# Scan outputs and w_out kept on chip across the border between the scan and the last stage of an encoder layer

**Profiler page.** How to read it: one execution, slowest core, us unless ns; L and a number is a source line. 1 busy time by engine, 2 the same in 40 slices (tenths; PEclk the granted TensorE clock), 3 DMA queues, 4 the chain that set the end, 5 groups by cost and what they waited for, 6 DMA issues and landing times. The chain is left out here.

```text
span 938.7 us, 20910 instructions; the slowest of 8 cores (910.4 to 938.7 us)
## 1 busy us (share of the span) xinstructions
PE 737.8 (79%) x8819; PEld 636.6 (68%) x8819; DVE 538.6 (57%) x1074; ACT 400.5 (43%) x815; POOL 250.4 (27%) x149
## 2 busy tenths in 40 slices
PE   0668449899999089979787877884195999999993
PEld 0567448799999055656566766774074999999992
DVE  4895352467756238858878799850467223323335
ACT  3553144434221268747756566441224333423420
POOL 2464520112000201011021212000426643563431
PEclk9899779999999579989968698765587888888997
DMA  6433153122311431030122120001982944654501
GB/s 214 130 112 108 44 155 86 57 91 74 109 37 50 121 92 43 15 91 14 57 69 61 58 59 15 14 15 26 278 280 61 309 136 145 220 173 135 180 1 45
DMA packets 84218, 93.43 MB, mean 100 GB/s; under 512 B 9784, under 2 KB 69755, under 8 KB 84125
## 3 DMA queue, kind: packets, MB, share of 16 engines
q1 hardware_dynamic: 84125, 92.09, 31.6%
HBM read 78.49 MB, written 13.58 MB: 98 GB/s over the span
## 5 line engine op out<-in xcount | busy, mean ns | idle before, releaser
L2215 POOL TENSOR_TENSOR ta_w_lo<-w_raw_in,ta_w_hi 128x2048 fp32r<-128x2048 f32 x22 | 103.3, 4718 | 83.9 <-ACT ta_w_hi L2261 83.9
L545 PE MATMUL fc_a<-h_hi,co_w_hi 128*128 128x390 f32 (+1 forms) x248 | 87.9, 354 | 24.7 <-DVE co_w_lo L935 11.3
L2470 PE MATMUL ta_A<-ta_x_hi,ta_w_hi 128*128 128x256 f32 x352 | 105.2, 299 | 1.4 <-DVE ta_x_lo L2368 1.4
L2470 PE MATMUL ta_A<-ta_x_hi,ta_w_lo 128*128 128x256 f32 x352 | 104.9, 298 | 0.0
L2470 PE MATMUL ta_A<-ta_x_lo,ta_w_hi 128*128 128x256 f32 x352 | 104.9, 298 | 0.0
L545 PE MATMUL fc_a<-h_hi,co_w_lo 128*128 128x390 f32 (+1 forms) x248 | 85.5, 345 | 0.0
L545 PE MATMUL fc_a<-h_lo,co_w_hi 128*128 128x390 f32 (+1 forms) x248 | 85.2, 344 | 0.0
L2470 PEld LDWEIGHTS ta_A<-ta_x_hi,ta_w_hi 128*128 128x128 f32 x352 | 74.2, 211 | 2.7 <-DVE ta_x_lo L2368 1.8
L2470 PEld LDWEIGHTS ta_A<-ta_x_hi,ta_w_lo 128*128 128x128 f32 x352 | 74.3, 211 | 0.8
L2470 PEld LDWEIGHTS ta_A<-ta_x_lo,ta_w_hi 128*128 128x128 f32 x352 | 74.2, 211 | 0.0
L2372 DVE TENSOR_TENSOR ta_w_lo<-ta_raw_out,ta_w_hi 128x2048 fp32r<-128x2048 f32 x11 | 25.2, 2293 | 84.6 <-ACT ta_w_hi L2261 84.6
(11 more groups left out here) (268 smaller groups left out, 1856.9 us busy)
## 6 DMA issues: line engine op xcount, KB each, us to landing
w_raw_in<-in_w_ffn_in SPq DMA_DIRECT2D x22, 1024.0 KB, 10.0
ta_raw_out<-in_w_ffn_out SPq DMA_DIRECT2D x11, 1024.0 KB, 5.0
co_w<-in_w_in SPq DMA_DIRECT2D x13, 512.0 KB, 5.4
sc_x<-scratch_chT SPq DMA_DIRECT2D x22, 256.0 KB
fr_x<-in_x SPq DMA_DIRECT2D x10, 512.0 KB, 3.9
w_raw_in<-in_w_out SPq DMA_DIRECT2D x4, 1024.0 KB, 16.8
sc_UV<-scratch_v SPq DMA_DIRECT2D x22, 128.0 KB, 3.0
scratch_chT<-co_sh SPq DMA_DIRECT2D x4, 576.0 KB, 3.1
```

The source lines that it names most:

```text
L545: last = nc.tensor.matmul(mm[:, group_bank(m, g), 0:cols.stop - cols.start], w[:, m % 2, k, :], x[:, k, cols], start=(j == 0), stop=(j == ...
L2215: nc.gpsimd.tensor_tensor(w_lo[:, i % 2, x, :], raw(i, x), w_hi[:, i % 2, x, :].bitcast(F32), ALU.subtract).then_inc(w_lo_done[x], 1)
L2470: last = nc.tensor.matmul(A[:, f % 4, x * OWN:(x + 1) * OWN], w[:, i % 2, x, (2 * k + q) * P:(2 * k + q + 1) * P], m[:, k, :], start=(j == ...
```

**Old kernel.**

- time, median of 3: 934.88 us
- the profiled execution, and the span of its slowest core (core 0): 940.5 us, 938.7 us
- busy over the span: TensorE, VectorE, ScalarE, GpSimd: 79%, 57%, 43%, 27%
- DMA share, 560 to 640 us (scan) and 651.3 to 680 us: 0.05 and 0.80
- TensorE busy, 651.3 to 680 us and 680 to 721.4 us: 3.77 of 28.70 us and 29.71 of 41.40 us
- TensorE busy and granted clock, 721.4 to 780 us: 58.60 of 58.60 us, 0.84
- the same, 780 to 840 and 840 to 900 us: all of it, 0.88
- first residual (VectorE, L2345) begins: 702.14 us
- low part of 128x2048 weights: VectorE (L2372), GpSimd (L2215), mean: 2293 ns, 4718 ns

**Task.**

```python
def encoder_layer(x, lp, cos, sin):
    proj = x @ lp['w_in']
    y_rwkv = rwkv7_bidir(...)      # ends in:
    #   o = o[0] + flip(o[1])                        two directions of the scan
    #   o = (o - mean) * rsqrt(var + GN_EPS) * gn_g + gn_b    per head of 64
    #   bonus = sum(r * (k0 + k1) * r_k) * v
    #   out = (o + bonus) * (sigmoid(g_lo) @ gate_up)
    y_attn = axial_gqa(...)
    mix = jnp.concatenate([y_rwkv, y_attn], axis=-1) @ lp['w_out']
    x = layer_norm(DEEPNORM_ALPHA * x + mix, lp['ln1_g'], lp['ln1_b'])
    gate, up = jnp.split(x @ lp['w_ffn_in'], 2, axis=-1)
    ffn = (jax.nn.silu(gate) * up) @ lp['w_ffn_out']
    return layer_norm(DEEPNORM_ALPHA * x + ffn, lp['ln2_g'], lp['ln2_b'])
```

**Patch.** The scan outputs stay in the SBUF tile in which the scan makes them. The freed slot of the scan's queue loads w_out, one transfer of 1 MB after each of the four last units, into the place of that unit's gram matrices; values and constants are loaded while the last unit runs. `tail` begins with the attention output and the gate. All passes of the group norm are VectorE's but for the two powers; GpSimd splits only the later pairs of w_ffn_in, and VectorE the first. The low parts of w_out and the passes of the group norm alternate on VectorE. The high and low parts of w_out lie in the second part of the FFN weights' room, so the first pair of w_ffn_in is loaded as soon as two and four blocks of w_out are split, and h and the norm's vectors are loaded behind it.

```diff
 
 
+def raw_pair(q, x):
+
+    return ((3, 0), (1, 2))[q][x]
+
+
...
+
+class Ahead:
+
+
+    def __init__(self, nc, at, sem):
+        own = RING * 2 * RH * P
+        base = at.base + 4 * own
+        self.sc = placed(nc, "w_sc", base, [P, UNITS - OUTER, RW + RH])
+        base += 4 * (UNITS - OUTER) * (RW + RH)
+        self.raw_in = placed(nc, "w_raw_in", at.base, [P, 4, 2 * D])
+        self.v = placed(nc, "ta_v", base, [P, OWN_TILES, RW])
+        self.gn_g = placed(nc, "ta_gn_g", base + 4 * 2 * RW, [P, RW])
+        self.ident = placed(nc, "ta_ident", base + 4 * 3 * RW, [P, P])
+        self.gn_b = placed(nc, "ta_gn_b", base + 4 * (3 * RW + P), [P, RW])
+        self.gate_up = placed(nc, "ta_gate_up", base + 4 * (4 * RW + P), [P, RW])
+        self.w_out_loaded = [sem(f"w_out_loaded{n}") for n in range(WOUT_LOADS)]
+        self.const_loaded = sem("ta_const")
...
         half = lambda c: slice(c * CHUNK, (c + 1) * CHUNK)
@@ -1490,10 +1518,24 @@
                         at = un.tile * P + c * CHUNK
                         sp.dma_start(UV[half(1 - c), un.ring, c, :], d["v"][at:at + CHUNK, :]).then_inc(v_loaded[un.ring], 16)
 
-                def store(un):
-                    sp.wait_ge(out_ok, 2 * (un.o + 1))
-                    evicted(sp, un, "bt")
-                    sp.dma_start(d["scan"][un.s, (un.tile - OWN0) * P:(un.tile - OWN0 + 1) * P, :], out[:, un.o, :]).then_inc(out_stored, 16)
+                def load_w_out(un):
+
+                    sp.wait_ge(emitted, un.o + 1)
+                    k, row = PROJECTED[2 * un.o], raw_row(2 * un.o)
+                    assert row == 2 * un.ring
+                    sp.dma_start(ahead.raw_in[:, row // 2, :].rearrange("p (k c) -> p k c", k=2),
+                                 d["w_out"][k * P:(k + 2) * P, :].rearrange("(k p) c -> p k c", p=P)).then_inc(ahead.w_out_loaded[un.o], 16)
+
+                def load_const(_):
+
+                    taken(sp, units[-1], "bt")
+                    sp.wait_ge(tR_ok, UNITS - OUTER)
+                    sp.wait_ge(rkd_ok, UNITS - OUTER)
+                    for t in range(OWN_TILES):
+                        sp.dma_start(ahead.v[:, t, :], d["v"][(OWN0 + t) * P:(OWN0 + t + 1) * P, :]).then_inc(ahead.const_loaded, 16)
+                    for to, of in ((ahead.gate_up[64:128, :], d["gate_up"]), (ahead.ident[:, :], d["ident"]),
+                                   (ahead.gn_g[:, :], d["gn_g"].partition_broadcast(P)), (ahead.gn_b[:, :], d["gn_b"].partition_broadcast(P))):
+                        sp.dma_start(to, of).then_inc(ahead.const_loaded, 16)
 
...
-                moves += [(un.u + STORE_AT, store, un) for un in units[OUTER:]]
+                moves += [(un.u + STORE_AT, load_w_out, un) for un in units[OUTER:]]
+                moves += [(UNITS - 1 + CONST_AT, load_const, None)]
...
-                sp.wait_ge(out_stored, 16 * (UNITS - OUTER))
+                sp.wait_ge(ahead.const_loaded, 16 * 6)
...
         with nc.Block() as block:
             @block.sync
             def _(sp):
-                for t in range(OWN_TILES):
-                    for z in range(2):
-                        sp.dma_start(sc[:, t, z, :], d["scan"][z, tok(t), :]).then_inc(in_loaded[t], 16)
-                    sp.dma_start(v[:, t, :], d["v"][(OWN0 + t) * P:(OWN0 + t + 1) * P, :]).then_inc(in_loaded[t], 16)
+                sp.dma_start(aT[:, :, :], d["oT"].rearrange("(k p) t -> p k t", p=P)).then_inc(aT_loaded, 16)
                 sp.dma_start(gate[64:128, :], d["lora"][64:128, OWN0 * P:COLS]).then_inc(gate_loaded, 16)
...
-                for to, of in ((gate_up[64:128, :], d["gate_up"]), (ident[:, :], d["ident"]),
-                               (gn_g[:, :], d["gn_g"].partition_broadcast(P)), (gn_b[:, :], d["gn_b"].partition_broadcast(P))):
-                    sp.dma_start(to, of).then_inc(const_loaded, 16)
-                sp.dma_start(aT[:, :, :], d["oT"].rearrange("(k p) t -> p k t", p=P)).then_inc(aT_loaded, 16)
-                rows = KT // WOUT_LOADS
-                for n, k in enumerate(PROJECTED[::rows]):
-                    sp.dma_start(o_raw[:, k * D:(k + rows) * D].rearrange("p (k c) -> p k c", k=rows),
-                                 d["w_out"][k * P:(k + rows) * P, :].rearrange("(k p) c -> p k c", p=P)).then_inc(w_out_loaded[n], 16)
-                sp.dma_start(h[:, :, :], d["h"].rearrange("(t p) c -> p t c", p=P)).then_inc(h_loaded, 16)
-                for x, name in enumerate(("ln1_g", "ln1_b")):
-                    sp.dma_start(norm[:, x, :], d[name].partition_broadcast(P)).then_inc(norm_loaded, 16)
+
+                def load_norms():
+                    sp.dma_start(h[:, :, :], d["h"].rearrange("(t p) c -> p t c", p=P)).then_inc(h_loaded, 16)
+                    for x, name in enumerate(("ln1_g", "ln1_b")):
+                        sp.dma_start(norm[:, x, :], d[name].partition_broadcast(P)).then_inc(norm_loaded, 16)
 
                 view = d["w_ffn_in"].rearrange("(k p) n -> p k n", p=P)
...
@@ -2158,7 +2186,7 @@
                             wait(sp, w_lo_done[x], i)
                         elif i < 2:
 
-                            sp.wait_ge(o_lo_done, KT)
+                            sp.wait_ge(o_lo_done, 4 * i + 2 * x + 2)
                         else:
...
+                        if i == 0 and x == UP:
+                            load_norms()
...
-                def values(t):
-                    pool.wait_ge(centred, t + 1)
-                    nc.gpsimd.tensor_tensor(heads(v[:, t, :]), heads(v[:, t, :]), spread(sc[:, t, 0, RW:RW + RH]), ALU.mult).then_inc(vb_made, 1)
-                    if t == 0:
-                        pool.wait_ge(const_loaded, 64)
-                    pool.wait_ge(vb_made, t + 1)
-                    nc.gpsimd.tensor_tensor(v[:, t, :], v[:, t, :], gn_b[:, :], ALU.add).then_inc(vb_done, 1)
-
...
-                def combine(t):
-                    pool.wait_ge(scaled, t + 1)
-                    o = sc[:, t, 0, 0:RW]
-                    nc.gpsimd.tensor_tensor(o, o, gn_g[:, :], ALU.mult).then_inc(gn_done, 1)
-                    pool.wait_ge(gn_done, t + 1)
-                    pool.wait_ge(vb_done, t + 1)
-                    nc.gpsimd.tensor_tensor(o, o, v[:, t, :], ALU.add).then_inc(o_done, 1)
-
...
-                values(0)
                 root(0)
-                values(1)
                 root(1)
-                combine(0)
-                combine(1)
-                pool.wait_ge(norm_loaded, 32)
                 for t in range(OWN_TILES):
                     layer_root(0, t)
-                for i in range(PAIRS):
+                for i in range(1, PAIRS):
                     lo(i, GATE)
                     lo(i, UP)
...
                 def split(i, x):
                     act.wait_ge(w_loaded[x][i % 2], 16 * (i // 2 + 1))
                     if i < 2:
-                        act.wait_ge(product_done, OWN_TILES)
+                        if i == 1 or x == OUT:
+                            act.wait_ge(product_done, OWN_TILES)
                     else:
...
-                for t in range(OWN_TILES):
-                    squares(t)
+                split_out(0)
+                squares(0)
+                split_out(1)
                 act.wait_ge(aT_loaded, 16)
                 nc.scalar.activation(m_hi[:, ATTENDED:, :], aT[:, :, :], ACT.Copy).then_inc(m_hi_done, 1)
-                for n in range(KT):
+                squares(1)
+                for n in range(2, KT):
                     split_out(n)
...
@@ -2323,13 +2332,20 @@
 
                 def scale(t):
                     dve.wait_ge(rstd_done, t + 1)
-                    o = heads(sc[:, t, 0, 0:RW])
-                    nc.vector.tensor_tensor(o, o, spread(rstd[:, t, :]), ALU.mult).then_inc(scaled, 1)
+                    o = sc(t, 0)[:, 0:RW]
+                    v_done = step.inc(nc.vector.tensor_tensor(heads(v[:, t, :]), heads(v[:, t, :]), spread(sc(t, 0)[:, RW:RW + RH]), ALU.mult))
+                    nc.vector.tensor_tensor(heads(o), heads(o), spread(rstd[:, t, :]), ALU.mult).then_inc(scaled, 1)
+                    dve.wait_ge(step_v, v_done)
+                    v_done = step.inc(nc.vector.tensor_tensor(v[:, t, :], v[:, t, :], gn_b[:, :], ALU.add))
+                    dve.wait_ge(scaled, t + 1)
+                    o_made = step.inc(nc.vector.tensor_tensor(o, o, gn_g[:, :], ALU.mult))
+                    dve.wait_ge(step_v, o_made)
+                    nc.vector.tensor_tensor(o, o, v[:, t, :], ALU.add).then_inc(o_done, 1)
...
                 centre(0)
+                split_out(0)
                 centre(1)
-                variance(0)
-                variance(1)
                 dve.wait_ge(m_hi_done, 1)
                 nc.vector.tensor_tensor(m_lo[:, ATTENDED:, :], aT[:, :, :], m_hi[:, ATTENDED:, :].bitcast(F32), ALU.subtract).then_inc(m_lo_done, 1)
+                variance(0)
+                split_out(1)
+                variance(1)
+                split_out(2)
```

(94 more changed lines are left out.)

**Forecast.** A serial 70 us bridge between scan and FFN, not an engine, was taken as the bound. Projection 16 us and layer norm 4 us less made 20 us, less 1 to 2 us for late weights or clock: 916 us, range 909 to 924.

**After the run.** New time over old: 0.9867, so faster.

The changed kernel takes 922.5 us (median of 5 runs) against 934.88 us for the kernel before (5 runs on the same chip). The ratio is 0.9867 with a 95% interval of 0.9824 to 0.9910, so the change saves 1.3%, 12.4 us by the medians; 19 had been forecast. (The ratio leaves out the runs in which the cores of one die were slowed: 926.7 and 955.0 us of the changed kernel, 946.9 us of the kernel before.)

What follows compares the result with a forecast made beforehand.

Steps and rivals of the forecast that it cites:

- 19 had been forecast: Whole kernel: first FFN matmul 20 us sooner, less 1 to 2 us for late weights or a slower clock; predicted 916 us.
- The kernel is bound there by a serial bridge: Between scan and FFN: w_out transfer (15.07 us), behind store and reloads, holds the bridge; without them it starts near 652.
- VectorE's list becomes the limit: Projection: VectorE's passes and splits from 652 end near 680, where the second half had started at 696.09: 16 us less.
- The prices of the list: VectorE before the projection's second half: twenty-two group norm passes at 0.69 us, eight w_out splits at 1.2 us.
- The last layer norm pass falls from 5.5 to 1.3 us: Before the first FFN matmul: 5.52 us beside GpSimd's split becomes 1.3 with VectorE splitting the first pair: 4 us less.
- 1 to 2 us for a slower clock: Start of the FFN: 1 to 2 us taken off the gain for late weights or a slower clock.
- The scan itself should not move: Scan: four transfers go into it, but its DMA is 5% busy, so its time should stay.
- The strongest way to the other side: Scan and FFN: w_out loads delay scan inputs; TensorE's clock 0.80, not 0.87, costs 17 us: 938 us; slower given 0.03.
- The size of the bridge: From the scan's last output at 651.25 to the first FFN matmul at 721.40: 70 us, TensorE working about half.
- The FFN keeps its length: FFN behind the bridge: all TensorE at a granted clock of 0.84 to 0.88, length unchanged.

**Why the prediction was right in its direction and too high in its gain.**

**The main cause: the serial stretch (the bridge) between the last scan output and the first FFN matmul became 13.7 us shorter** (mean of eight cores, 66.3 to 52.7 us). Nothing else gained. The first projection matmul came 14.7 us sooner behind the last scan output, and the stretch from the first residual to the first FFN matmul took 4.4 us less; against that the stretch between the first projection matmul and the second half of the projection grew by 3.2 us and the first tile of the second half by 2.2.

Undoing one part at a time shows what made it. With w_out loaded in the last stage again the bridge was 4.8 us longer, with the scan outputs sent through DRAM again 4.6 us, and with the first pair of FFN weights split by GpSimd again 3.7 us. Each part was undone alone, so the three need not add up to the whole, though they nearly do (13.1 us). The group norm on VectorE is worth nothing: with four of its passes per tile back on GpSimd the bridge was 0.7 us shorter. Against the gain stand 3.0 us that the scan's last four outputs lost (54.4 to 57.4 us).

Point by point:

- *The kernel is bound there by a serial bridge that waits for w_out, the store and the reloads.* Right. From the last scan output to the first projection matmul it took 24.9 us before and 10.2 after, and 15.2 with the w_out transfer alone put back, 15.0 with the store and the reloads alone put back.
- *VectorE's list becomes the limit, and the second half of the projection starts 16 us sooner.* Right on the core it was read from: core 0 went from 44.8 us (651.25 to 696.09) to 29.4 us (640.69 to 670.04), 15.5 less. The prices of the list were right, too (0.68 to 0.70 us for a pass, 1.22 for a split). The limit was VectorE's list only in part. The chain ran through the gate's transfer and TensorE's attention rows first, and VectorE waited 2.1 us for TensorE's first turned tile; its last splits of w_out then held TensorE back, which stood still for 4.9 us.
- *The last layer norm pass falls from 5.5 to 1.3 us.* Right: 5.51 to 1.30 us, and 5.51 again with that split put back on GpSimd. The Trainium skill, "SBUF — State Buffer", section "SBUF: two separate sides", says that GpSimd and VectorE share a port pair, that a VectorE instruction with two SBUF inputs needs it against a GpSimd instruction that reads SBUF, and that whichever starts first has it for its whole instruction; this case agrees, since with that split put back VectorE's pass ended 1.1 us after GpSimd's split of 4.49 us, which had begun 0.06 us ahead of it.
- *1 to 2 us for a slower clock.* A little low. TensorE waits 4.9 us ahead of the second half, and the granted clock in the first tile behind the wait was 0.65 to 0.72 on the eight cores; the first tile took 8.3 us instead of 6.1. With twenty matmuls that nobody reads in the gap the clock was 1.00 on four cores and 0.81 to 0.90 on the other four, and the tile took 6.1 us in the mean. So the cost is 2.2 us.
- *The scan itself should not move, since its DMA is 5% busy.* This step failed. A mean load says nothing of a transfer that comes at the wrong moment. While the first 1 MB of w_out arrived, TensorE came to a stop that lasted 2.2 to 3.1 us on every core, always after the 53rd of 64 matmuls between which there is no wait; the first of the three intervals between scan outputs grew from 18.8 to 22.5 us. With the transfers out of the scan it was 18.7 us and the row was whole. With the first transfer issued past that place it was 20.0 us and the row whole on seven cores of eight (0.9 us on the eighth), though as many bytes moved. Nor does the transfer slow the matmuls beside which it runs: issued 3.1 us later, behind the store of the outputs, it ran beside the whole row, and one core of eight stopped for 0.9 us, two for 0.2 and 0.1 us. What goes with the stop is a 16 KB packet of the instruction queue. Eight profiles of eight cores have 34 stops of over 0.4 us at this place. In all of them TensorE went on 1.2 to 1.6 us after such a packet had ended, and on the 30 cores without one the packet had started 0.6 to 1.4 us ahead of the scan output instead of just at its end or behind it. So by all that the traces show the stop is a wait for TensorE's next instructions, and a transfer at the wrong moment makes them late. Why it does is not shown, and in one of the two stops of 0.9 us no w_out transfer was on its way. From the first to the last output, TensorE's stops that no instruction ends add up to 3.6 us instead of 0.9, which is 2.7 of the 3.0 us.
- The Trainium skill, "Runtime: NRT & Kernel Launch", section "Instruction fetch mechanics", calls the cost of crossing a block of instructions "mostly hidden". At this place that holds here where the packet started ahead of the scan output (no stop), and not where the 1 MB transfer came first (2.2 to 3.1 us); the measurement decides.
- *The strongest way to the other side: the w_out loads delay the scan's inputs, and the FFN's clock falls to 0.80, 938 us.* It came true in small part. The scan lost 3.0 us, by the stops above. The granted clock from 780 to 840 us was 0.85 to 0.91 on the eight cores, and the FFN took 2.2 us more, not 17.
- *The size of the bridge.* All of the sum was read from core 0, whose bridge was 70.1 us, the longest of the eight; the mean is 66.3. That overstated the gain by 3.8 us for a typical core: on core 0 the bridge shrank by 17.5 us and on the mean core by 13.7. The kernel's time is that of whichever core is last, and core 0 is last only in some runs.
- *The FFN keeps its length.* Right on cores 0 to 3, 217.2 and 218.1 us. On cores 6 and 7 it went from 206 to 213 us with a granted clock of 0.91 instead of 1.00 from 780 to 840 us. On cores 4 and 5 it stayed at 213. In four profiles of a later session all cores had 204 to 206 us at a clock of 1.00 with the same FFN code, so this moves between chips and executions. Whether the change has a part in it stays open.

The rest is arithmetic. The mean span of the two profiles fell by 10.5 us, from 924.4 to 913.9: 13.7 less in the bridge, 2.2 more in the FFN, and 0.9 later at the scan's end (the scan's 3.0, less 2.1 us by which that execution was ahead of the other before it). The forecast had 19: 20 in the bridge, less 1 to 2, where a typical core had 13.7, nothing for the scan where it lost 3, and nothing for the FFN.

What early w_out is worth after both effects is small, if anything. With the four transfers late the ratio to the kernel before was 0.9913 (0.9893 to 0.9932), with them early 0.9867 (0.9824 to 0.9910), on two chips; the intervals overlap.

**What to carry to other kernels.**

Read the size of a saving from all cores, not from the one that the page shows: here the slowest core of the execution before had the longest bridge of the eight, 70.1 us where the mean was 66.3. When a large transfer is moved into a stage that hardly uses DMA, look in the trace for stops of the engines without a releaser while it runs, and shift its issue if there is one. And where waits lie side by side, each one put back alone costs less than its length: here, with w_out loaded in the last stage again, the bridge was 4.8 us longer though VectorE waited 7.9 us for its first split.

**What was not expected of the hardware.**

- With a 1 MB transfer on its way TensorE stopped for 1.5 to 3.7 us at a place of the program where it waits for no one, on all eight cores of four profiles, until 1.2 to 1.6 us after a late 16 KB packet of the instruction queue. With the transfer issued 3.1 us later, or 6.6 to 7.9 us later, one core of eight stopped there, for 0.9 us.
- VectorE's passes with two SBUF inputs took 1.5 to 1.8 us instead of 0.68 beside short passes of GpSimd (core 1), and two of its eight 128x1024 splits 2.3 instead of 1.22, so that eight passes taken off its list were not worth having.
- A wait of 4.9 us in front of 24 matmuls cost 2.2 us in them by the granted clock (0.68 on core 3, against 1.00 with the wait filled), and twenty matmuls whose result nobody reads gave it back.
